# The first projections of a hybrid block reordered: squares added by VectorE, two index units by k, half a block at the end of the index scores, attention's first pair loaded early

## The edit

- `StreamedNorm` (TensorE sums the squares of each row block as it comes) is replaced in `project_index` by `HalfNorm`: VectorE adds the eight blocks of squares, and TensorE sums once over the partitions. The squares lie in the index queries' room.
- The first two weight blocks are loaded behind x's fifth row block. Units (0, h) and (1, h) alternate by k. The order of the units is new: four units of the first half stand ahead of the second half's. Two more pairs of rounded weight tiles hold blocks 2 and 3, whose remainders VectorE makes.
- TensorE multiplies the first half of block 5 at the end of `index_scores`, into an accumulator that now lives through both stages; `project_and_select` does its second half.
- The q and k of attention's first pair are loaded by `project_and_select` into the weights' raw buffers, and `attend` uses the identity that is already there.

```diff
+def dense_half(pe, acc, w, u, hi, lo, h):
+    cut = slice(h * HALF, (h + 1) * HALF)
+    for k in range(KB):
+        col = slice(k * P, (k + 1) * P)
+        pe.matmul(acc[:, cut], w.hi[u][:, col], hi[:, k, cut], start=(k == 0), stop=False)
+        pe.matmul(acc[:, cut], w.hi[u][:, col], lo[:, k, cut], start=False, stop=False)
+        last = pe.matmul(acc[:, cut], w.lo[u][:, col], hi[:, k, cut], start=False, stop=(k == KB - 1))
...
+    def __init__(self, nc, ctx, name, common, ring, squares=None):
         self.eps, self.ones, self.mean, self.ident = common
         self.ring = ring
-        self.sq = ctx.sb(f"{name}_squares", [P, ring, HALF], F32)
+        self.sq = ctx.sb(f"{name}_squares", [P, ring, HALF], F32) if squares is None else squares
...
-    units = [(0, 0), (1, 0), (0, 1), (1, 1)] + [(j, h) for j in range(2, INDEX_BLKS) for h in range(NH)]
-    done_after = {u: n for n, u in enumerate(units)}
-    KEY_TURNED, KEY_BACK = (2, 0), (3, 1)
+def project_index(nc, io, common, gain, x, hi, lo, qz, kiT, room, wi, w):
+    order = [((0, 0), (1, 0)), ((2, 0),), ((3, 0),), ((0, 1), (1, 1)), ((2, 1),), ((3, 1),), ((4, 0),), ((4, 1),)]
+    units = [u for group in order for u in group]
+    place_of = {u: n for n, u in enumerate(units)}
+    KEY_TURNED, KEY_BACK = (2, 1), (4, 0)
...
-        nx = [StreamedNorm(nc, ctx, f"pre{h}", common, (3, 6)[h]) for h in range(NH)]
+        nx = [HalfNorm(nc, ctx, f"pre{h}", common, n, qz[:, PAIRS - n // 2:PAIRS, :].rearrange("p b (h c) -> p (b h) c", h=NH)) for h, n in enumerate((2 * PAIRS, 2 * PAIRS - 2))]
+        more_hi, more_lo = [[ctx.sb(f"w_in_more_{n}{u}", [P, KB * P], F32R) for u in range(2)] for n in ("hi", "lo")]
+        w_hi, w_lo = [w.hi[0], w.hi[1], *more_hi, w.hi[0]], [w.lo[0], w.lo[1], *more_lo, w.lo[0]]
...
-        zki, kt, twice = [nx[1].sq[:, 2 * n:2 * n + 2, :].rearrange("p a c -> p (a c)") for n in range(3)]
+        zki, kt, twice = [room[:, n * SEQ:(n + 1) * SEQ] for n in range(1, 4)]
...
-            for h in range(NH):
+            def load_x(h):
                 for k in range(KB):
                     sp.dma_start(x[:, k, cut[h]], io["xT"][:, k, cut[h]]).then_inc(x_loaded[h][k], 16)
-                sp.dma_start(w.raw[:, h, :], io["w_in"][ORDER[h]]).then_inc(w.loaded[h], 16)
+            load_x(0)
+            sp.wait_ge(x_loaded[0][KB // 2], 16)
+            for u in range(2):
+                sp.dma_start(w.raw[:, u, :], io["w_in"][ORDER[u]]).then_inc(w.loaded[u], 16)
+            sp.wait_ge(x_loaded[0][KB - 1], 16)
+            load_x(1)
             sp.dma_start(idx_ln[:, :], io["idx_ln"]).then_inc(ln_loaded, 16)
             for j in range(2, INDEX_BLKS + 2):
                 w.load(sp, io["w_in"][ORDER[j]], j, j % 2)
...
+            def round_weights(j):
+                act.wait_ge(w.loaded[j % 2], 16 * (j // 2) + 16)
+                if j == 4:
+                    act.wait_ge(w.multiplied, 3)
+                act.activation(w_hi[j][:, :], w.raw[:, j % 2, :], ACT.Copy).then_inc(w.rounded, 1)
...
-                if n == 0:
-                    act.wait_ge(nx[1].summed, KB)
+                if n == 2:
+                    act.wait_ge(nx[1].added, KB - 1)
...
             for k in range(KB):
                 square(0, k)
-            nx[0].take_root(act)
-            act.wait_ge(w.loaded[0], 16)
-            act.activation(w.hi[0][:, :], w.raw[:, 0, :], ACT.Copy).then_inc(w.rounded, 1)
-            for k in range(4):
-                square(1, k)
+            round_weights(0)
+            nx[0].take_root(act, 0)
+            round_weights(1)
             for k in range(KB):
                 round_row(0, k)
-                if k + 4 < KB:
-                    square(1, k + 4)
-                if k == 4:
-                    act.wait_ge(w.loaded[1], 16)
-                    act.activation(w.hi[1][:, :], w.raw[:, 1, :], ACT.Copy).then_inc(w.rounded, 1)
-            nx[1].take_root(act)
+                if k:
+                    square(1, k - 1)
+                if k in (4, 6):
+                    round_weights(2 + (k == 6))
+            copy(0)
+            square(1, KB - 1)
+            copy(1)
+            copy(2)
+            nx[1].take_root(act, 0)
             for k in range(KB):
                 round_row(1, k)
-                if k == 3:
-                    copy(0)
-                if k == KB - 2:
-                    copy(1)
-            for n in range(2, len(units)):
-                j, h = units[n]
+                if k == 2:
+                    copy(3)
+            copy(4)
+            round_weights(4)
+            for n in range(5, len(units)):
                 copy(n)
-                if h == 1 and j + 2 < INDEX_BLKS + 1:
-                    w.round(act, j + 2, (j + 2) // 2, j % 2)
-                if n == done_after[KEY_TURNED]:
+                if units[n] == KEY_TURNED:
                     act.wait_ge(kt_copied, 2)
                     act.activation(sd[:, :], mv[:, :, 1], ACT.Sqrt, bias=ln_eps[:, 0:1]).then_inc(rooted, 1)
+                if units[n] == (3, 1):
+                    w.round(act, INDEX_BLKS, INDEX_BLKS // 2, INDEX_BLKS % 2)
         @block.gpsimd
...
+            w.credit_split(pool)
+            for j in range(2):
+                w.remainder(pool, j, j)
+            pool.wait_ge(w.split, INDEX_BLKS + 1)
+            w.remainder(pool, INDEX_BLKS - 1, 0)
+            w.remainder(pool, INDEX_BLKS, INDEX_BLKS % 2)
         @block.tensor
         def _(pe):
             w.credit_multiplied(pe)
-            for k in range(KB):
-                nx[0].sum(pe, k)
+            nx[0].sum(pe, 0)
             nx[0].spread_inverse(pe, 0)
-            for k in range(3):
-                nx[1].sum(pe, k)
-            for n, (j, h) in enumerate(units):
-                pe.wait_ge(w.split, j + 3)
-                need(pe, copied, n - 1)
+            for group in order:
                 for k in range(KB):
-                    if n == 0 and 3 <= k + 2 < KB:
-                        nx[1].sum(pe, k + 2)
-                    if j == 0:
-                        pe.wait_ge(lo_ready, h * KB + k + 1)
...
-                    col = slice(k * P, (k + 1) * P)
-                    for b, (w_part, row) in enumerate(((w.hi, hi), (w.hi, lo), (w.lo, hi))):
-                        last = pe.matmul(acc[:, n % 2, :], w_part[j % 2][:, col], row[:, k, cut[h]], start=(k == 0 and b == 0), stop=(k == KB - 1 and b == 2))
-                last.then_inc(w.multiplied if h else half_done, 1)
-                if n == 0:
-                    nx[1].spread_inverse(pe, 0)
-                if (j, h) == KEY_TURNED:
-                    pe.wait_ge(copied, done_after[(0, 1)] + 1)
-                    for t in range(TILES):
-                        last = pe.transpose(ps_k[:, t, :], zki[:, t * P:(t + 1) * P], ident[:, :])
-                    last.then_inc(kt_done, 1)
-                if (j, h) == KEY_BACK:
+                    for j, h in group:
+                        n = place_of[j, h]
+                        if k == 0:
+                            pe.wait_ge(w.split, j + 3)
+                            need(pe, copied, n - 1)
+                        if j == 0:
+                            pe.wait_ge(lo_ready, h * KB + k + 1)
+                        col = slice(k * P, (k + 1) * P)
+                        for b, (w_part, row) in enumerate(((w_hi[j], hi), (w_hi[j], lo), (w_lo[j], hi))):
+                            last = pe.matmul(acc[:, n % 2, :], w_part[:, col], row[:, k, cut[h]], start=(k == 0 and b == 0), stop=(k == KB - 1 and b == 2))
+                        if k == KB - 1:
+                            last.then_inc(w.multiplied if h else half_done, 1)
+                    if group == ((3, 0),) and k == 3:
+                        nx[1].spread_inverse(pe, 0)
+                    if group == (KEY_TURNED,) and k == 3:
+                        pe.wait_ge(copied, place_of[0, 1] + 1)
+                        for t in range(TILES):
+                            last = pe.transpose(ps_k[:, t, :], zki[:, t * P:(t + 1) * P], ident[:, :])
+                        last.then_inc(kt_done, 1)
+                if group == ((2, 0),):
+                    nx[1].sum(pe, 0)
+                if group == (KEY_BACK,):
...
                     dve.wait_ge(hi_ready, h * KB + k + 1)
                     dve.tensor_tensor(lo[:, k, cut[h]], normed[:, k % 2, :], hi[:, k, cut[h]].bitcast(F32), ALU.subtract).then_inc(lo_ready, 1)
+                if h == 1:
+                    for j in (2, 3):
+                        dve.wait_ge(w.rounded, j + 1)
+                        dve.wait_ge(w.split, j + 2)
+                        dve.tensor_tensor(w_lo[j][:, :], w.raw[:, j % 2, :], w_hi[j][:, :].bitcast(F32), ALU.subtract).then_inc(w.split, 1)
+                for k in range(KB):
+                    nx[h].add(dve, 0, k)
...
+            for n, j in ((1, FIRST_Q + PAIRS), (0, FIRST_Q)):
+                sp.wait_ge(zstored[place(j)], 16 * z_stores(j))
```

(94 more changed lines are left out.)

## The program it belongs to

```python
h = rms_norm(x, norm_mix_pre)
z = h @ w_in                       # RWKV columns, then q, k, v, qi, ki, wi
# DSA: index scores, the best 256 keys of each query, attention over these
act = relu(einsum('bqhd,bsd->bqsh', qi, layer_norm(ki)) * idx_scale)
score = einsum('bqsh,bqh->bqs', act, wi)          # masked by chunk
_, sel = top_k(score, 256)
logits = einsum('bqhd,bqkhd->bqkh', q, k[sel]) * scale + bias
y_dsa = softmax(logits) @ v[sel]
y = concat(rwkv7(z_rwkv), y_dsa) @ w_out; x += rms_norm(y)
# then a feed-forward layer and a gated projection, each with its norms
```

## The kernel as it stood

| | |
|---|---|
| median of 3 runs | 1870.96 us (1864.89 to 1872.76) |
| profiled execution | 1869.98 us, span 1868.2 us |
| PE busy | 1710.1 us (92%) |
| DVE busy | 1151.4 us (62%) |
| ACT busy | 764.9 us (41%) |
| POOL busy | 318.3 us (17%) |
| first half: root taken, first `h_lo` ready, first index matmul | 20.97, 26.74, 29.34 us |
| VectorE in the projections: one scale of a row block, one `h_lo` | 0.75, 0.69 us |
| last index unit ends, `index_scores` begins on TensorE | about 101.4, 102.33 us |
| one step of the bit search in the selection | about 3.8 us |

### One profiled run, no edit

The page is one execution under the profiler, slowest core; times in us unless marked ns, Lnnn a source line. Parts: engine busy times, 40 slices in busy tenths (PEclk is TensorE's granted clock), DMA queues, the critical chain, the costliest instruction groups (busy, mean ns, idle before and its releaser), DMA issues.

```text
span 1868.2 us, 34085 instructions
## 1 busy us (share of the span) xinstructions
PE 1710.1 (92%) x14120; PEld 1371.1 (73%) x14120; DVE 1151.4 (62%) x2145; ACT 764.9 (41%) x1207; POOL 318.3 (17%) x291
## 2 busy tenths in 40 slices
PE   8978999999688688897599999999999999999896
PEld 7735777778455478786478788888888888888685
DVE  3479899989588347676337565544446644444755
ACT  4264745565466433332244333322333322223541
POOL 1101233322133101222122110000021000001322
PEclk9998999999799889998599999999999999999998
DMA  4101134543110321300353332323332333233222
GB/s 137 35 3 42 47 116 118 158 160 113 47 46 25 150 86 49 94 13 14 124 189 102 100 92 91 102 91 101 94 98 91 120 106 101 91 101 94 78 77 90
DMA packets 87432, 167.53 MB, mean 90 GB/s; under 512 B 7216, under 2 KB 47824, under 8 KB 87280
## 3 DMA queue, kind: packets, MB, share of 16 engines
q1 hardware_dynamic: 86704, 164.32, 27.5%
q10 hardware_dynamic: 576, 1.05, 0.2%
HBM read 136.51 MB, written 28.84 MB: 89 GB/s over the span
## 4 chain that ended last, share of the span: by engine, by line
PE 48%; DVE 1%; ACT 1%; POOL 1%; DMA 0%; issue 0%; POOLq 0%; SPq 0%; ACTq 0%; DVEq 0%
PE acc L602 16%; PE acc L603 16%; PE acc L604 16%; DVE y L336 0%; DVE x L734 0%; DMA rows_raw<-y_rwkv 0%; PE post_spread L331 0%; POOL pre_squares_total L297 0%; DVE w_lo L670 0%; PE post_means L310 0%; POOL post_squares_total L297 0%; PE pre_spread L331 0%; PE pre_means L310 0%; ACT w_hi L506 0%; ACT ffn_hi_lo L567 0%
## 5 line engine op out<-in xcount | busy, mean ns | idle before, releaser
L602 PE MATMUL acc<-h_hi,w_hi 128*128 128x512 f32 x768 | 304.6, 397 | 21.8 <-DVE w_lo L670 15.8
L603 PE MATMUL acc<-h_lo,w_hi 128*128 128x512 f32 x768 | 300.8, 392 | 0.0
L604 PE MATMUL acc<-h_hi,w_lo 128*128 128x512 f32 x768 | 300.7, 392 | 0.0
L506 ACT ACTIVATE w_hi<-w_raw 128x1024 fp32r<-128x1024 f32 x160 | 168.4, 1053 | 142.6 <-DMA w_raw<-w_ffn 142.6
L670 DVE TENSOR_TENSOR w_lo<-w_raw,w_hi 128x1024 fp32r<-128x1024 f32 x160 | 206.5, 1292 | 7.5 <-ACT w_hi L506 7.5
L602 PE MATMUL acc<-ffn_hi_lo,w_hi 128*128 128x512 f32 x512 | 200.3, 391 | 1.3 <-DVE ffn_hi_lo L718 1.3
L604 PE MATMUL acc<-ffn_hi_lo,w_lo 128*128 128x512 f32 x512 | 199.2, 389 | 0.0
L603 PE MATMUL acc<-ffn_hi_lo,w_hi 128*128 128x512 f32 x512 | 199.2, 389 | 0.0
L602 PEld LDWEIGHTS acc<-h_hi,w_hi 128*128 128x128 f32 x768 | 145.1, 189 | 54.7 <-DVE w_lo L670 16.5
L297 POOL TENSOR_TENSOR post_squares_total<-post_squares_total,post_squares 128x512 f32<-128x512 f32 x40 | 57.3, 1433 | 693.5 <-ACT post_squares L290 692.0
L237 PE MATMUL z_acc<-h_hi,w_in_hi 128*128 128x512 f32 x416 | 165.8, 399 | 8.4 <-PEq L1827 8.4
(11 more groups left out here) (301 smaller groups left out, 3439.5 us busy)
## 6 DMA issues: line engine op xcount, KB each, us to landing
w_raw<-w_ffn SPq DMA_DIRECT2D x128, 512.0 KB, 3.5
w_in_raw<-w_in SPq DMA_DIRECT2D x31, 512.0 KB, 3.6
rwkv_factors<-rs_then_masks_and_values SPq DMA_DIRECT2D x28, 512.0 KB, 6.4
factors<-rwkv_factors SPq DMA_DIRECT2D x32, 448.0 KB, 6.8
w_raw<-w_out SPq DMA_DIRECT2D x16, 512.0 KB, 3.6
w_raw<-w_gate SPq DMA_DIRECT2D x16, 512.0 KB, 3.5
rs_then_masks_and_values<-xT SPq DMA_DIRECT2D x16, 256.0 KB, 6.3
x<-xT SPq DMA_DIRECT2D x16, 256.0 KB, 4.0
```

The lines of the kernel that those rows point to most:

```text
L506: act.activation(wh[:, g % RING, :], w_raw[:, g % RING, :], ACT.Copy).then_inc(rounded, 1)
L602: pe.matmul(out, w_hi, a_hi, start=first, stop=False)
L603: pe.matmul(out, w_hi, a_lo, start=False, stop=False)
L604: return pe.matmul(out, w_lo, a_hi, start=False, stop=last)
```

## Measured

Change in run time: -1.1%.

| | before | changed |
|---|---|---|
| median | 1868.58 us (1864.89 to 1872.76, 4 runs) | 1846.22 us (1845.39 to 1850.76, 4 runs) |
| ratio | | 0.989, 95% interval 0.987 to 0.991 |
| profiled execution, span | 1869.98 us, 1868.2 us | 1850.76 us, 1849.1 us |
| PE, DVE, ACT, POOL busy | 1710.1, 1151.4, 764.9, 318.3 us | 1685.2, 1161.9, 764.6, 315.4 us |
| granted clock, mean | 0.963 | 0.966 |

The changed kernel is 22.4 us faster by the medians. The two traces differ by 19.1 us; the other three runs of the changed kernel took 1845.4 to 1846.4 us. Run again later, it took 1851.97 us beside 1867.89 us of the kernel before, a ratio of 0.9913 (0.9898 to 0.9929). So the gain is 16 to 22 us.

The account below looks back on a forecast made before the run. TensorE was taken to bound the stages touched; savings of 13 us (projections), 5 (half block) and about 5 (attention's first pair) sum to 23 to 24 us: 1870.96 - 24 = 1847 us, 8 times in 10 between 1840 and 1856.

Parts of the forecast that it names:

- The projections save 13 us, with dense matmuls from 25.5 us on: Start, index projections: without the sums on TensorE, dense work from about 25.5 us; scores begin near 89 instead of 102.3 us.
- Two alternating units can't outrun VectorE's 1.44 us per row block: Index projections: 2 us allowed for this limit, as much for the second half, within the stage's 64 to 65 us.
- The first matmul at 25.5 us: Start of the index projections: without the sums, dense TensorE work was expected from about 25.5 us.
- The half block hides 5.5 us and is worth 5: TensorE's 8.4 us wait before the selection: block starts at 146.8 us, ends before 154.5, hides 5.5 us; counted 5.
- VectorE may absorb a little of this: Selection: VectorE, busy 298 of 332 us, may absorb a little of the half block's saving, so 5 us was counted.
- The projections' 13 us pass through the selection whole: Selection: not stated as a step; the sum counted the 13 us from the earlier index scores in full.
- Attention's early pair is worth 5 us: Attention's first logits, 9.5 us after TensorE's last work: with q and k already there, scaling starts about 5 us sooner.
- The denser start could cost granted clock later: Last 1218 us: clock 0.96 falling to 0.93 costs about 38 us, giving 1885 us; slower by over 0.5%: chance 0.02.
- the sum of 23 to 24 us: Whole kernel: total saving from projections (13 us), half block (5 us) and attention's early pair (about 5 us).

## Review

### Why the prediction was right

The forecast was 1847 us (1840 to 1856); the changed kernel took 1846.22 us, and 1851.97 us when run again later. The main cause of the gain is the new projections at the start: the index scores begin 13.6 us earlier (88.7 instead of 102.3 us). With the old projections put back the kernel took 1860.5 us, 8.5 to 14 us more than the changed one's two medians, and attention began 10.0 to 10.9 us later.

- *The projections save 13 us, with dense matmuls from 25.5 us on.* Right: 13.6 us (12.2 to 14.4 us in the other traces that have them unaltered), with the first matmul at 25.59 us. Four things make it up. The first matmul comes 3.7 us earlier, since VectorE adds the squares. The matmuls of the first unit are no longer interrupted by 1.7 us of small ones behind five of its row blocks (8.5 us). They leave the pace of 1.2 GHz after 8 to 14 matmuls, where before all 24 kept it; the prediction put the whole length of that unit down to the sums. And two units alternate: with the alternation alone undone the scores begin 6.0 us later. The four don't simply add up, since later stalls take part of them back. No run separates the first three; that the sums kept the pace low is argued from the two kernels with the sums and the seven without.
- *Two alternating units can't outrun VectorE's 1.44 us per row block.* Nearly right: TensorE needs 1.36 us at 2.4 GHz and had a late start at 1.2 GHz; it ran without a gap, 12.8 us for 48 matmuls. With one unit at a time it waited 0.4 us for most row blocks.
- *The first matmul at 25.5 us.* Right in the number, through two effects that it does not name and that largely cancel. The root was taken 3.7 us earlier than before (17.24 instead of 20.97 us), but the norm's diagonal took 3.40 us instead of 0.88, because GpSimd's weight remainders now ran beside it. With GpSimd held back the diagonal took 0.87 us and the first matmul came at 24.07 us.
- *The half block hides 5.5 us and is worth 5.* This is the term that was mis-sized: the step "VectorE may absorb a little of this" took off 0.5 us and named the wrong engine. The block was hidden as forecast (the wait ahead of the selection fell from 8.4 to 2.0 us). But right behind it TensorE waits 2.2 us for weight remainders, whose rounding stands behind the bit search on ScalarE; without the half block these waits are gone. So the lead was 17.2 us at the first RWKV pair. With the old projections 3.2 us of the half block reached attention.
- *The projections' 13 us pass through the selection whole.* This the sum took for granted, and it is not so. Behind the first RWKV pair the lead shrank from 17.2 to 12.0 us at attention's beginning (15.8 to 12.9 us when run again): TensorE waits 2.1 us (1.4 us) for the bias table's DMA, and the 12 (8) matmuls behind it run at half clock. The half block is not the cause, since without it the wait was 2.1 us too. With the old projections it was 0.3 us. Loading the tables ahead of the large stores took the wait away and left 14.9 us of lead. Between the kernel without the half block and those with it, the half block's net worth up to attention is 1 to 3.5 us.
- *Attention's early pair is worth 5 us.* Right: from attention's beginning to its first logits the lead grows by 5.2 us, and by 0.1 us with the loads put back. In the time, 1854.4 us with a ratio 0.2% above the changed kernel's, less of it is seen than in the trace's first logits (3.7 us, with intervals that overlap).
- *The denser start could cost granted clock later.* It did not: 0.96 in the last 1219 us, as before.

So the sum of 23 to 24 us was 5 to 6 us too large for what the changed parts brought at attention's first logits (17.2 and 18.2 us), and 6 to 9 us at its last output: 13.6 - 1.6 + 5.2 - 2.5 = 14.7 us in the trace of the changed kernel, 17.7 us when run again. In these two traces another 4.6 and 2.5 us came in the RWKV recurrence, which the change does not touch and whose length varied by 8 us between traces. The forecast also started from 1870.96 us, where the median before is now 1868.58 us. The range held because it left room for such amounts; that the point came within 1 us of the first median is in part luck.

Left open: why the bias table landed 5.5 to 6.3 us after its issue in the six kernels with the new projections that load it behind the stores, and 4.6 us before and with the old projections, behind the same stores; why one kernel kept 2.4 GHz behind a wait of 1.4 us for it and another did not; and whether the recurrence is really some us shorter behind an earlier start, since the kernel before has only one trace here.

### What to carry to other kernels

Where a producer hands over row blocks slower than one unit of matmuls eats them, let two units share each block: it was worth 6 us at the end of the stage here and about 3 us two stages later, and costs only an accumulator and a second weight block in time. Don't put small matmuls between large ones at the start without looking at the spacing of the large ones: it stayed at 0.43 us here while the small ones lasted and for nine matmuls more, and the row of the granted clock did not show it. When the busiest engine is sped up, look at the loads that so far landed just in time (a wait of 0.2 us in the profile before) and put small tables ahead of large stores. Follow a lead through the stages, trace by trace, instead of trusting a difference of medians: the untouched stage varied by more than two of the three parts were worth.

### What the runs showed of the hardware

- GpSimd held VectorE up. VectorE's four writes of a 128x128 diagonal, one input each, took 3.40 us beside GpSimd's subtraction of two SBUF tiles and 0.87 us without it. Two of the four ended 0.08 us behind the end of a GpSimd subtraction (18.43 and 20.94 us against 18.35 and 20.86 us), the other two took 0.28 us. A subtraction of two SBUF tiles on VectorE took 1.67 us instead of 0.69 in the kernel with GpSimd held back, and 2.07 us once in the kernel before, each time beside GpSimd. VectorE's scaling of a row block, with one input in SBUF and one in PSUM, took its usual 0.75 us beside it. The Trainium skill, "SBUF — State Buffer", section "Who interferes with whom", says that the two share a port pair, that whoever issues first holds it for the whole instruction, and that VectorE needs it for an operation with two SBUF inputs and for a `tensor_scalar` in its two-port mode. The traces agree with that: each time GpSimd had begun first.
- TensorE's clock behind a wait: after the wait of 2.1 us for the bias table the granted clock was 0.76 in a slice of 10 us, and 12 matmuls came 0.43 us apart (1.2 GHz) before they came 0.23 us apart (2.4 GHz). Six traces have such a wait, of 1.4 to 2.1 us; five show 7 to 12 matmuls at the low level behind it, and one, with 1.4 us, shows none. In the one-by-one kernel, with a gap of 0.4 us before every third matmul, the clock stayed at 2.4 GHz once it had risen. The Trainium skill, "TensorE: Matmul & The Clock Gate", section "What's actually happening", has the same two levels and calls the low one the default that activity releases.
- TensorE's pace at the start: with blocks of eight 128x1 matmuls between them, all 24 matmuls of 128x512 of the first unit came 0.43 us apart, over 18.8 us without a pause; without these blocks the spacing fell to 0.23 us after 8 to 14 matmuls in seven traces. The profile's granted clock read 1.00 in both stretches.
- Behind a burst of 512 KB transfers, a table of 128 KB took 4.6 us to land in two kernels and 5.5 to 6.3 us in six others, though the transfers in the queue were the same.
